# All eight chunks of the experts' gate and up as split products, with the tokens' low parts last

**Trace summary.** One profiled execution on the slowest core, in us unless ns is written; L12 is line 12 of the kernel. 1 busy time (PEld: TensorE's weight loads), 2 busy tenths in 40 slices (PEclk: granted clock), 3 DMA queues, 4 the chain that ended last, 5 costly groups with the idle time before them and its releaser, 6 DMA issues.

```text
span 1107.4 us, 17623 instructions
## 1 busy us (share of the span) xinstructions
PE 1061.4 (96%) x5991; PEld 796.5 (72%) x5991; DVE 748.3 (68%) x1332; ACT 646.5 (58%) x850; POOL 262.8 (24%) x180
## 2 busy tenths in 40 slices
PE   5999999999999999999999999999999999999991
PEld 5999458999669888666667666766667666766660
DVE  4733834633934575787788777887788778887762
ACT  4374343432643313677767776677767776677662
POOL 1001320000000101233333333333333333333321
PEclk8999999999999899999999999999999999999996
DMA  9500336050953525899999999999999999999945
GB/s 300 225 4 31 142 143 229 1 229 27 379 211 157 227 79 192 288 359 375 368 367 369 368 377 363 351 357 357 364 366 369 359 356 358 369 367 374 361 113 172
DMA packets 64342, 299.02 MB, mean 270 GB/s; under 512 B 12591, under 2 KB 15227, under 8 KB 39718
## 3 DMA queue, kind: packets, MB, share of 16 engines
q1 hardware_dynamic: 49102, 261.93, 61.7%
q0 software_dynamic: 15200, 36.55, 13.4%
HBM read 281.34 MB, written 34.00 MB: 285 GB/s over the span
## 4 chain that ended last, share of the span: by engine, by line
PE 90%; DMA 3%; DVE 3%; ACT 2%; SPq 1%; issue 1%; POOLq 0%; ACTq 0%; DVEq 0%
PE pair L1920 23%; PE pair L181 18%; PE pair L1954 16%; PE pair L1933 10%; PE pair L1659 5%; PE pair L1905 5%; PE pair L1562 3%; PE pair L1940 1%; DMA regA<-in_w_in 1%; PE pS L1868 1%; PE pair L1752 1%; PE pair L1760 1%; PE pS L1731 1%; DMA acc_rows<-regL 1%; DMA regL<-h_rows,regL 1%; DVE regL L1113 1%
## 5 line engine op out<-in xcount | busy, mean ns | idle before, releaser
L1920 PE MATMUL pair<-w_hi,h_parts 128*96 128x512 f32 x768 | 267.7, 430 | 0.0
L715 POOL DMA_INDIRECT acc_rows<-regL x64 | 93.0, 1453 | 389.8 <-ACT regL L1032 275.2
L1920 PEld LDWEIGHTS pair<-w_hi,h_parts 128*96 128x96 f32 x768 | 121.5, 165 | 69.7 <-issue 33.9
L1954 PE MATMUL pair<-w_hi,act_parts 128*96 128x512 f32 x512 | 165.0, 404 | 2.6 <-DVE act_parts L1509 2.6
L706 POOL DMA_INDIRECT regL<-h_rows,regL x65 | 139.7, 2148 | 74.7 <-DVE regL L1351 49.4
L1032 ACT ACTIVATE regL<-pair,regL 96x1024 f32<-96x1024 f32 x64 | 71.1, 1110 | 125.0 <-PE pair L1954 125.0
L1455 DVE TENSOR_TENSOR lo_A<-regA,w_hi 128x1536 fp32r<-128x1536 f32 x64 | 111.9, 1749 | 0.2 <-ACT w_hi L992 0.2
L1954 PEld LDWEIGHTS pair<-w_hi,act_parts 128*96 128x96 f32 x512 | 80.2, 167 | 29.9 <-issue 2.8
L992 ACT CAST w_hi<-regA 128x1536 fp32r<-128x1536 f32 x64 | 94.7, 1482 | 0.0
L1505 DVE TENSOR_TENSOR lo_B<-regB,w_hi 128x2048 fp32r<-128x2048 f32 x32 | 73.4, 2293 | 29.6 <-ACT w_hi L1027 29.6
L1505 DVE TENSOR_TENSOR lo_A<-regA,w_hi 128x2048 fp32r<-128x2048 f32 x32 | 73.4, 2292 | 24.7 <-ACT w_hi L1027 24.7
(11 more groups left out here) (344 smaller groups left out, 2207.3 us busy)
## 6 DMA issues: line engine op xcount, KB each, us to landing
regA<-in_exp_w_gate SPq DMA_DIRECT2D x32, 1024.0 KB, 9.1
regA<-in_exp_w_up SPq DMA_DIRECT2D x32, 1024.0 KB, 12.2
regA<-in_exp_w_down SPq DMA_DIRECT2D x32, 1024.0 KB, 14.0
regB<-in_exp_w_down SPq DMA_DIRECT2D x32, 1024.0 KB, 15.3
regB<-in_exp_w_gate SPq DMA_DIRECT2D x16, 1024.0 KB, 10.0
regB<-in_exp_w_up SPq DMA_DIRECT2D x16, 1024.0 KB, 13.6
regC<-in_exp_w_gate SPq DMA_DIRECT2D x16, 1024.0 KB, 9.2
regC<-in_exp_w_up SPq DMA_DIRECT2D x16, 1024.0 KB, 12.6
```

The costliest lines, as they stand in the source:

```text
L715: pool.indirect_dma_start(acc_rows, bass.IndirectOffsetOnAxis(ap=kept[0:SLOTS, r, 0:1].bitcast(U32), axis=0), yX[r][0:SLOTS, :], None, bou ...
L1920: ins = pe.matmul(out, x, w, start=False, stop=half == 1 and k == CUT_K - 1 and s == 2, skip_group_check=True)
L1954: ins = pe.matmul(pair[2][0:SLOTS, h, :], act_parts[:, x, k, :], w[:, k, cols], start=k == 0 and s == 0, stop=k == KF - 1 and s == 2)
```

**Timings so far.**

- median of 3 runs: 1110.73 us (1109.42 to 1127.9)
- profiled execution: 1109.17 us, span 1107.4 us, granted clock 0.982
- TensorE busy: 1061.4 us (96%)
- VectorE busy: 748.3 us (68%)
- ScalarE busy: 646.5 us (58%)
- stretch 800 to 900 us: TensorE, VectorE, ScalarE busy: 100.00, 80.75, 72.27 us
- the same stretch: granted clock, DMA share, GB/s: 1.00, 1.02, 363

**Reference program.**

```python
def body(acc, blk):
    tok, wt, e = blk
    xb = h_pad[tok]
    a = jax.nn.silu(xb @ w_gate[e]) * (xb @ w_up[e])
    yb = (a @ w_down[e]).astype(jnp.float32) * wt[:, None]
    return acc.at[tok].add(yb), None
```

**Modification.** Chunks 0 and 1 of gate and up become split products like the others, so each half has four chunks. Within a half TensorE takes all products of high with high first, then those with the weights' low parts, then those with the tokens' low parts, and waits for the tokens' low parts only ahead of these. The high parts of down's weights move to a buffer of their own, which overlays rows that the sums start from; ScalarE waits ahead of the loop until those have been stored. GpSimd's scatter of a block comes one block later in its order, behind the next gather. At the end the last block's down weights are cast and subtracted earlier.

```diff
-WHOLE_K = 2
-CUT_K = (KD - WHOLE_K) // 2
-CUT = CUT_K * 256
+CUT_KS = (range(0, KD // 2), range(KD // 2, KD))
+CUT = KD * 256
...
-        with nc.sbuf_tensor("w_hi", [P, 8192], F32R) as w_hi:
+        with nc.sbuf_tensor("w_hi", [P, 8320], F32R) as w_hi:
...
+        with nc.sbuf_tensor("unused_L4", [P, 4160], F32), nc.sbuf_tensor("wd_parts", [P, KF * D], F32R) as wd_parts:
+            pass
...
-        hX = view(regL, 12024, WHOLE_K, SLOTS)
...
-        WG_hi = [view(w_hi, 5120, 2, 2, CUT), view(w_hi, 0, 2, 2, CUT)]
-        last_hi = view(w_hi, 5120, KF, D)
+        WG_hi = [view(w_hi, 4160, 2, CUT), view(w_hi, 0, 2, CUT)]
+        last_hi = view(w_hi, 4160, KF, D)
...
-        WD_hi = view(w_hi, 3072, KF, D)
+        WD_hi = view(wd_parts, 0, KF, D)
...
                 gather((j + 1) % PAIR, (j + 1) % RING, b + 1)
-                if not (peeled and j < 2):
-                    scatter((j - 2) % RING, b - 2)
+                if not (peeled and j < 3):
+                    scatter((j - 3) % RING, b - 3)
...
-            for left in (2, 1):
+            for left in (3, 2, 1):
...
-                k0 = WHOLE_K + half * CUT_K
-                a.copy(WG_hi[r % 2][:, half], WG[r][:, :, k0 * FE:(k0 + CUT_K) * FE]).then_inc(wg_hi, 1)
+                lo, hi = CUT_KS[half][0] * FE, (CUT_KS[half][-1] + 1) * FE
+                a.copy(WG_hi[r % 2][:, :, lo:hi], WG[r][:, :, lo:hi]).then_inc(wg_hi, 1)
...
-                a.copy(hX[:, :, :], pair[1][:, :, 0:SLOTS])
-                a.copy(h_parts[:, 0], pair[1][:, :, SLOTS:(1 + CUT_K) * SLOTS]).then_inc(turned_a, 1)
+                a.copy(h_parts[:, 0], pair[1][:, :, 0:KD // 2 * SLOTS]).then_inc(turned_a, 1)
...
                 start_sums(t)
+            a.wait_ge(sums_landed, 16 * NTT)
...
             last = n_turns * RING - 1
+            cut_down(RING - 1, last, n_turns, last_hi)
             at(last - 1)
             silu(last)
             table(ACT.Sqrt)
-            cut_down(RING - 1, last, n_turns, last_hi)
...
-                v.tensor_tensor(WG_lo[r][:, :, cols], WG[r][:, :, cols], WG_hi[r % 2][:, half].bitcast(F32),
+                v.tensor_tensor(WG_lo[r][:, :, lo:hi], WG[r][:, :, lo:hi],
+                                WG_hi[r % 2][:, :, lo:hi].bitcast(F32),
                                 ALU.subtract).then_inc(wg_lo, 1)
...
-                v.tensor_tensor(h_parts[:, 1], pair[1][:, :, SLOTS:(1 + CUT_K) * SLOTS], h_parts[:, 0].bitcast(F32),
+                v.tensor_tensor(h_parts[:, 1], pair[1][:, :, 0:KD // 2 * SLOTS], h_parts[:, 0].bitcast(F32),
...
             at(last - 1)
+            cut_down(RING - 1, last, last_hi)
             gate(last)
             keep(RING - 1, last)
-            cut_down(RING - 1, last, last_hi)
...
-                    pe.wait_ge(turned_d, b + 1)
-                for k in range(CUT_K):
-                    kk = half * CUT_K + k
-                    x_hi, x_lo = (h_parts[:, x, half, k * SLOTS:(k + 1) * SLOTS] for x in range(2))
-                    for s, (x, w) in enumerate(((x_hi, hi[:, :, k, :]), (x_lo, hi[:, :, k, :]), (x_hi, lo[:, :, WHOLE_K + kk, :]))):
-                        ins = pe.matmul(out, x, w, start=False, stop=half == 1 and k == CUT_K - 1 and s == 2,
-                                        skip_group_check=True)
+                    pe.wait_ge(turned_a, b + 1)
+                    if not first:
+                        pe.wait_ge(act_b, b + RING)
+                for s, (x, w) in enumerate(((0, hi), (0, lo), (1, hi))):
+                    if half == 0 and s == 2:
+                        pe.wait_ge(turned_d, b + 1)
+                    for k in CUT_KS[half]:
+                        n = k % (KD // 2)
+                        ins = pe.matmul(out, h_parts[:, x, half, n * SLOTS:(n + 1) * SLOTS], w[:, :, k, :],
+                                        start=k == 0 and s == 0, stop=k == KD - 1 and s == 2, skip_group_check=True)
...
-                for k in range(WHOLE_K):
-                    pe.matmul(pair[0][0:SLOTS, 0, :].rearrange("p (s f) -> p s f", s=2), hX[:, k, :], w[:, :, k, :],
-                              start=k == 0, stop=False, skip_group_check=True)
...
-                gate_up_whole(j, b, i, first=peeled and j == 0)
-                gate_up(j, b, 0)
+                gate_up(j, b, 0, first=peeled and j == 0)
```

More of the change, by code:

```diff
@@ L264, in trunk @@
             pass
-        with nc.sbuf_tensor("unused_L3", [P, 10872], F32), nc.sbuf_tensor("h_parts", [P, 2, 2, CUT_K * SLOTS], F32R) as h_parts:
+        with nc.sbuf_tensor("unused_L4", [P, 4160], F32), nc.sbuf_tensor("wd_parts", [P, KF * D], F32R) as wd_parts:
+            pass
+        with nc.sbuf_tensor("unused_L3", [P, 10872], F32), nc.sbuf_tensor("h_parts", [P, 2, 2, KD // 2 * SLOTS], F32R) as h_parts:
             pass
@@ L1452, in cut_up @@
                 v.wait_ge(wg_hi, 2 * b + half + 1)
-                k0 = WHOLE_K + half * CUT_K
-                cols = slice(k0 * FE, (k0 + CUT_K) * FE)
-                v.tensor_tensor(WG_lo[r][:, :, cols], WG[r][:, :, cols], WG_hi[r % 2][:, half].bitcast(F32),
+                lo, hi = CUT_KS[half][0] * FE, (CUT_KS[half][-1] + 1) * FE
+                v.tensor_tensor(WG_lo[r][:, :, lo:hi], WG[r][:, :, lo:hi],
+                                WG_hi[r % 2][:, :, lo:hi].bitcast(F32),
                                 ALU.subtract).then_inc(wg_lo, 1)
@@ L1903, in turn, with gate_up @@
                 for k in range(KD):
-                    h, n = (k, 0) if k < WHOLE_K else ((k - WHOLE_K) // CUT_K, 1 + (k - WHOLE_K) % CUT_K)
+                    h, n = k // (KD // 2), k % (KD // 2)
                     ins = pe.transpose(pair[1][:, h, n * SLOTS:(n + 1) * SLOTS], g3[0:SLOTS, k, :], ident[0:SLOTS, 0:SLOTS])
                 ins.then_inc(turned, 1)
-            def gate_up(r, b, half):
+            def gate_up(r, b, half, first=False):
                 out = pair[0][0:SLOTS, 0, :].rearrange("p (s f) -> p s f", s=2)
-                hi = WG_hi[r % 2][:, half].rearrange("p s (k f) -> p s k f", k=CUT_K)
+                hi = WG_hi[r % 2].rearrange("p s (k f) -> p s k f", k=KD)
                 lo = WG_lo[r].rearrange("p s (k f) -> p s k f", k=KD)
```

**Forecast.** VectorE was to replace TensorE as the limit, at 10.0 to 10.1 us a block against 9.97; 64 times +0.05 us, about +3 us, with the edges about zero, gave 1114 us, range 1102 to 1126 us.

**Outcome.** The edit cost 0.69% of the run time.

The changed kernel takes 1117.37 us (median of 4 runs, 1115.68 to 1118.25) against 1110.08 us for the kernel before: a ratio of 1.0069, with a 95% interval of 1.0053 to 1.0085. It is slower by 0.7%.

A forecast was written before the change was run, and what follows sets the result against it.

The forecast's parts named there:

- The sum's +3 us: Expert stage: 64 blocks times +0.05 us, as VectorE's period of 10.0 to 10.1 us replaces TensorE's 9.97.
- VectorE becomes the limit: Expert stage: larger subtractions make VectorE, not TensorE, set the block's period, at 10.0 to 10.1 us.
- the way to clearly slower: Expert stage: down weights' cast still makes VectorE wait, 0.4 us a block, giving 1139 us; over 2% slower had chance 0.08.
- I expect no further wait: Expert stage: taking the tokens' low parts last lets TensorE start before VectorE is done, so no wait is added.
- TensorE's saving: Expert stage: two float32 products (1.80 us) go, six split products (1.38 us) come; TensorE's own period falls 0.42 us.
- The edges come to about zero: Outside the regular blocks: earlier gather, added wait ahead of the loop and end moved by a cast come to about zero.

**Why the prediction was right, and what it missed.**

**The direction and the range: right.** Forecast were 1114 us in a range of 1102 to 1126, and no change over 2%; measured were 1117.37 us, slower by 0.7%. The main cause of the outcome is that the time taken off TensorE could not be used: VectorE, which got more work, now needs 9.96 us for a block, as long as TensorE needed before (9.97), and the transfers need about 10.28 us once the lead of the loads is used up. With both lightened (gathers and scatters move 8 of 96 slots, and VectorE makes the low parts of one of four token chunks; the rest is left out) the same TensorE program ran its blocks in 9.67 us and the kernel took 1091.05 us.

That the time came so near is luck in part. The sum's +3 us were for VectorE's blocks at 10.0 to 10.1 us; these took 9.96 and cost nothing. In their place stand 7.1 us that the transfers cost, a term that the sum did not have.

**VectorE becomes the limit: right.** The prediction summed VectorE's work at 8.83 us, added 1.08 us for two larger subtractions of weights and 0.2 us for that of the tokens, and let 0.1 us go for overlap: 10.0 to 10.1 us. The subtractions measured 2.28 and 0.94 us and the block 9.96 us, with both former waits gone. With the tokens' subtraction cut to 0.35 us and nothing else changed, the first 27 blocks ran in 9.67 us, so it was VectorE that held them at 9.96. The waits of VectorE for the cast of the down weights, which the prediction feared as the way to clearly slower, do not appear from 520 to 1060 us.

**"I expect no further wait": the step that failed.** The prediction looked for waits between engines and found that ScalarE has room; it did not ask whether the loads keep up. Late in the loop the cast of the gate and up weights waits for their load, 36.2 us in all, and from 839.65 us on 23 blocks take 10.28 us in place of 9.97: 7.1 us, more than the whole difference of the spans. With gathers and scatters cut to 8 of 96 slots (the other rows left out) and all else kept, the loads landed in 7.2 us, all 61 blocks took 9.91 us, and the kernel took 1106.95 us, 0.37% less than the kernel before. The sign of it stood in the trace before: the same loads landed 9.3 us after issue at 520 to 600 us and 24.8 us after it at 1000 to 1060 us, and they were used 25.8 us after issue. A block's weights are three matrices of 1,048,576 bytes, 3.15 MB, and its rows some 0.53 MB (25.6 MB over the 48 blocks of the kernel before between 520 and 1000 us); at the 362 GB/s that the kernel after moved there, that is 10.2 us.

The Trainium skill, "HBM Reference", section "Specifications (TRN2)", gives 358 GB/s for each core when both cores of a pair stream, and about 425 GB/s for a core that streams alone. The 362 GB/s look like the first figure, but with gathers and scatters of 8 slots, and no other change, the kernel moved 383 to 433 GB/s in those fortieths of the stretch 600 to 700 us in which its DMA engines were busy nine tenths or more, which agrees with the second; so it is rather the rows among the weights that bring the rate down here.

**TensorE's saving: 0.30 us, not 0.42.** The prediction priced six added split products at 0.23 us each. Where nothing holds TensorE, in the kernel with both lightened, the 24 products take 2.85 + 2.79 = 5.64 us, 0.235 each, where before the two whole chunks took 1.80 and the 18 split ones 4.14: 0.30 us are saved, and the block is 9.67 us at best, not 9.55.

**The edges come to about zero: nearly.** The added wait ahead of the loop, 4.70 us in which ScalarE waits for the stored rows, goes with a first regular block of TensorE that starts 2.3 us later (462.04 against 459.73). The end is 1.5 us shorter: the last down products start after a gap of 1.68 us in place of 2.61 and keep the pace of the loop (1088.09 to 1091.1 us, 3.0 us, against 4.6), while what follows them, the last scatters above all, takes 22.8 us against 21.8. The earlier gather was said to cost nothing; with the old order put back the kernel took 1114.12 us, 1.0037 of the time before against 1.0069, so the order cost some 0.3%. Why it costs 0.04 to 0.1 us in most blocks was not settled.

**What to carry to other kernels.**

When work is moved from the engine that sets the period, add up what each other engine needs in that period with its waits taken out, and do the same for the transfers: bytes of a period over the rate of the loop. A ring of prefetched buffers hides a shortage of transfers from every list of waits; it shows in the time from issue to landing, read early and late in the loop and held against the time from issue to first use. Two limits that lie 3% apart must both be moved before the gain below them can be had.

**What the runs showed of the hardware that was not expected.**

In this kernel the gathers and scatters of rows take more of the DMA engines than their bytes say. From 520 to 1000 us of the kernel after (queue, packets, MB, share of 16 engines):

```profile
q1 hardware_dynamic: 20356, 148.22, 80.6%
q0 software_dynamic: 10594, 25.35, 21.7%
```

Rows are 15% of the bytes and 21% of the engines' time: 0.86% of the engines for a MB of rows, 0.54% for a MB of weights. The packets of the rows are also smaller, 2.4 KB on average against 7.3; whether that, the indirect addresses or the adding makes the difference was not tested. Nor is it a fixed price: with 8 slots and the small subtraction 2.63 MB of rows took 5.6% over the same stretch. And a DMA share of 1.02 does not tell whether the loads keep up: before, it was 1.02 from 520 to 600 us, where landing times stayed at 9.3 us, and 1.02 from 800 to 900 us, where they grew.
